# Two branch projections by seven block products, in two passes with the f32 sum kept in DRAM

## The edit

Branches a and c become units of seven block products like the others, with 4 contraction tiles in each product in place of 8. The stage is split into two passes over the eight column pairs: first g0 and a for every pair, with `mB + g0*ya` stored in f32 to a new DRAM tensor `mA`, then g2 and c for every pair, with `mA` loaded back. The gates have two weight homes each by the pair's parity, the two branches share two more, and the weights of the output projection have other homes and load times. The core of the diff:

```diff
+    mA = nc.dram_tensor("mA", [16, 128, NTOK], F32, kind="Internal").ap()
...
         def gate_sum(g, j):
 
-            a = {"r": (49648, 51184)[j % 2], "g1": 49648, "b": 51184, "g0": 41200, "g2": 48880}[g]
+            if g in ("a", "c"):
+                return [bf(43760 + i * 256, 256).rearrange("p (k n) -> p k n", k=4) for i in range(3)]
+            a = {"r": (49648, 51184)[j % 2], "g1": 49648, "b": 51184, "g0": 41200, "g2": 41200}[g]
             return [bf(a + i * 512, 512).rearrange("p (k n) -> p k n", k=8) for i in range(3)]
...
             def gate_product(dst, w, src, p, opens):
 
-                for k in range(8):
-                    y = t.matmul(in_parts(dst), w[:, k, :], src[:, :, k, p * 32:p * 32 + 32], start=opens and k == 0, stop=k == 7,
+                nk = w.shape[1]
+                for k in range(nk):
+                    y = t.matmul(in_parts(dst), w[:, k, :], src[:, :, k, p * 32:p * 32 + 32], start=opens and k == 0, stop=k == nk - 1,
                                  skip_group_check=not opens)
...
-                t.wait_ge(*g_in[gate_set(g, j)][u])
+                t.wait_ge(*raw_in(g, j)[u])
                 for p in range(2):
-                    ba.append(ring.take(t, "ga", u + (p,), (m_dve, ("y21",) + u + (p,)) if g == "b" else (m_act, ("s21",) + u + (p,))))
+                    ba.append(ring.take(t, "ga", u + (p,), (m_dve, ("y21",) + u + (p,)) if g in "abc" else (m_act, ("s21",) + u + (p,))))
...
-            def branch(name, src, w, j, freed):
-                for m, gi in pair_items(j):
-                    o, n = TG[gi]
-                    p = ring.take(t, "m" + name, (m, gi), (m_dve, (freed, m, gi)))
-                    nk = w.shape[2]
-                    for k in range(nk):
-                        x = t.matmul(p[:, 0:n], w[:, m % 2, k, :], src[:, k, o:o + n], start=k == 0, stop=k == nk - 1)
-                    x.then_inc(*m_pe(name, m, gi))
...
-                t.wait_ge(*wa_in[j % 2][j])
-                branch("a", aT, wa[j % 2], j, "ya")
+                gate_unit("a", j)
+            for j in range(8):
                 gate_unit("g2", j)
                 if j == 0:
                     t.wait_ge(*c_dve["c", NOWN - 1, 0])
                     t.wait_ge(*c_act["c", NOWN - 1, 1])
                     t.wait_ge(*c_act["cs", 0])
                     t.wait_ge(*c_dve["cs", 1])
-                t.wait_ge(*wc_in[j % 2][j])
-                branch("c", cT, wc[j % 2], j, "yc")
+                gate_unit("c", j)
...
-                if n == 0 and i % 4 == 0:
-                    t.wait_ge(*m_dve["m", 15, i // 4])
+                if n == 0 and i == 0:
+                    t.wait_ge(*m_dve["m", 14, 1])
...
+                    if g == "a" and j:
+                        a.wait_ge(*ma_out[m][2 * j - 2 + m])
+                    if g == "c":
+                        a.wait_ge(*(m_dve["m", 2 * j - 2 + m, 0] if j else ma_out[m][14 + m]))
...
-            def add_a(m, gi, x):
-                (o, n), y = TG[gi], prod[x % 2]
-                sigma_ready("g0", m, gi)
-                v.wait_ge(*m_pe["a", m, gi])
-                v.tensor_tensor(y[:, 0:n], sigma("g0", m)[:, o:o + n], bank("ma", m, gi)[:, 0:n], ALU.mult).then_inc(*m_dve("ya", m, gi))
-                if gi == GIS[0]:
-                    v.wait_ge(*mb_in[m % 2][m])
-                v.wait_ge(*m_dve["ya", m, gi])
-                z = kept_b[m % 2][:, o:o + n]
-                v.tensor_tensor(z, z, y[:, 0:n], ALU.add).then_inc(*m_dve("xa", m, gi))
-
-            def add_c(m, gi, x):
-                (o, n), y = TG[gi], prod[x % 2]
-                sigma_ready("g2", m, gi)
-                v.wait_ge(*m_pe["c", m, gi])
-                v.tensor_tensor(y[:, 0:n], sigma("g2", m)[:, o:o + n], bank("mc", m, gi)[:, 0:n], ALU.mult).then_inc(*m_dve("yc", m, gi))
-                v.wait_ge(*m_dve["yc", m, gi])
-                v.tensor_tensor(mT[:, m, o:o + n], kept_b[m % 2][:, o:o + n], y[:, 0:n], ALU.add).then_inc(*m_dve("m", m, gi))
-
-            for j in range(8):
-                gate_joins("g0", j, ("g2", j))
-                for x, (m, gi) in enumerate(pair_items(j)):
-                    add_a(m, gi, x)
-                gate_joins("g2", j, ("g0", j + 1) if j < 7 else None)
-                for x, (m, gi) in enumerate(pair_items(j)):
-                    add_c(m, gi, x)
+            v.wait_ge(*a_dve["a", 7, 2])
+            token_s1("a")
+            token_s2("a")
+
+            def times_gate(g, gate, j, m, half):
+
+                y = sigma_part(g, m, half)
+                v.wait_ge(*m_act[("s11", "s22", "s12")[m + (m == 1 and half == 0)], gate, j])
+                v.wait_ge(*m_dve[("c11", "c22", "c12")[m + (m == 1 and half == 0)], g, j, 1])
+                v.tensor_tensor(y, y, sigma_part(gate, m, half), ALU.mult).then_inc(*m_dve(g, 2 * j + m, half))
+
+            def plus_kept(g, j, m, half, x, y, z):
+
+                v.tensor_tensor(mT[:, 2 * j + m, :].rearrange("p (i n) -> p i n", n=128)[:, :, half * 64:half * 64 + x] if g == "c" else y,
+                                y, z, ALU.add).then_inc(*m_dve("m" if g == "c" else "xa", 2 * j + m, half))
+
+            def short_unit(g, gate, j, following):
+
+                joined(g, j, "c11", "gb", "p2", "e1", 0, 0)
+                times_gate(g, gate, j, 0, 0)
+                v.wait_ge(*mb_in[0][g, 2 * j])
+                v.wait_ge(*m_dve[g, 2 * j, 0])
+                plus_kept(g, j, 0, 0, 64, sigma_part(g, 0, 0), kept_part(0, 0))
+                joined(g, j, "c22", "ga", "p7", "e5", 1, 1)
+                if following:
+                    gate_sums(*following)
+                times_gate(g, gate, j, 1, 1)
+                joined(g, j, "c12", "gc", "p3", "e2", 1, 0)
+                times_gate(g, gate, j, 1, 0)
+                v.wait_ge(*mb_in[1][g, 2 * j + 1])
+                v.wait_ge(*m_dve[g, 2 * j + 1, 0])
+                whole = lambda x: x.rearrange("p (i n) -> p i n", n=128)
+                plus_kept(g, j, 1, 0, 128, whole(sigma(g, 1)), whole(kept_b[1]))
+                v.wait_ge(*m_act["s21", gate, j, 1])
+                if g == "a" and j:
+                    v.wait_ge(*ma_out[0][2 * j - 2])
+                for p in range(2):
+                    v.wait_ge(*m_pe["p4", g, j, p])
+                    v.tensor_tensor(sigma_part(g, 0, 1, p), sigma_part(gate, 0, 1, p), in_parts(bank("ga", g, j, p)), ALU.mult
+                                    ).then_inc(*m_dve("y21", g, j, p))
+                v.wait_ge(*m_dve["y21", g, j, 1])
+                plus_kept(g, j, 0, 1, 64, sigma_part(g, 0, 1), kept_part(0, 1))
+
+            for g, gate in (("a", "g0"), ("c", "g2")):
+                if g == "c":
+                    v.wait_ge(*c_dve["c", NOWN - 1, 0])
+                    v.wait_ge(*c_act["c", NOWN - 1, 1])
+                    v.wait_ge(*c_act["cs", 0])
+                    token_s1("c")
+                    token_s2("c")
+                for j in range(8):
+                    gate_joins(gate, j, (g, j))
+                    if j == 0:
+                        token_s4(g)
+                        token_s3(g)
+                    short_unit(g, gate, j, (gate, j + 1) if j < 7 else ("g2", 0) if g == "a" else None)
...
+            units = [(name, j) for pair in (("g0", "a"), ("g2", "c")) for j in range(8) for name in pair]
+            for x, (name, j) in enumerate(units):
+                g.wait_ge(*m_pe["p3", name, j, 1])
+                if x + 4 < len(units):
+                    (gates_in if name[0] == "g" else branch_in)(*units[x + 4])
...
+            for m in (1, 0):
+                s.dma_start(out=kept_b[m], in_=mB[m]).then_inc(*mb_in[m]("a", m))
+            for j in range(8):
+                for m in (1, 0):
+                    s.wait_ge(*m_dve["xa", 2 * j + m, 0 if m else 1])
+                    s.dma_start(out=mA[2 * j + m], in_=sigma("a", m)).then_inc(*ma_out[m](2 * j + m))
+                    if j < 7:
+                        s.dma_start(out=kept_b[m], in_=mB[2 * j + 2 + m]).then_inc(*mb_in[m]("a", 2 * j + 2 + m))
+                    else:
+                        s.wait_ge(*ma_out[m][m])
+                        s.dma_start(out=kept_b[m], in_=mA[m]).then_inc(*mb_in[m]("c", m))
+            for j in range(7):
+                for m in (1, 0):
+                    s.wait_ge(*m_dve["m", 2 * j + m, 0 if m else 1])
+                    s.wait_ge(*ma_out[m][2 * j + 2 + m])
+                    s.dma_start(out=kept_b[m], in_=mA[2 * j + 2 + m]).then_inc(*mb_in[m]("c", 2 * j + 2 + m))
```

More of the change, by code:

```diff
@@ L250, in gate_set @@
                 return (0, 2, 1)[(2 * j + (g == "b")) % 3]
-            return 0 if g == "g0" else 1
+            return j % 2
         def early(g):
@@ L257, in sums_key, with raw_in @@
         def sums_key(g):
-            return g if g == "b" else early(g)
+            return g if g in ("a", "b", "c") else early(g)
         def gate_raw(g, j):
```

(108 more changed lines are left out.)

## What the kernel has to compute

```python
h = x @ w_in
gates = sigmoid(h[..., :3 * D_MODEL]).reshape(B, T, 3, D_MODEL)
...
ya = spatial_gate(u, va, ...).reshape(B, T, 1024) @ w_proj_a
...
yb = (silu(h_g) * o) @ w_proj_b
...
yc = mem_attend(qm, mem_k, mem_v).reshape(B, T, 1024) @ w_proj_c
merged = gates[:, :, 0] * ya + gates[:, :, 1] * yb + gates[:, :, 2] * yc
x1 = standardize(ALPHA * x + merged @ w_out) * ln1_g + ln1_b
```

## Where the time went without the edit

| | before |
|---|---|
| time, median of 3 runs | 2545.07 us (2540.66 to 2547.26) |
| the profiled execution's own time | 2543.52 us |
| its span (slowest core; all: 2524.9 to 2542.0 us) | 2542.0 us |
| TensorE matmul busy (PE) | 2464.7 us, 97% |
| VectorE busy (DVE) | 1366.9 us, 54% |
| ScalarE busy (ACT) | 738.5 us, 29% |
| granted TensorE clock, mean of the slowest core | 0.990 |
| share of TensorE in the chain that ended last | 89% |

### Its profile

One profiled execution on the slowest core, in us unless ns is written; L12 is line 12 of the kernel. 1 busy time (PEld: TensorE's weight loads), 2 busy tenths in 40 slices (PEclk: granted clock), 3 DMA queues, 4 the chain that ended last, 5 costly groups with the idle time before them and its releaser, 6 DMA issues.

```text
span 2542.0 us, 51496 instructions; the slowest of 8 cores (2524.9 to 2542.0 us)
## 1 busy us (share of the span) xinstructions
PE 2464.7 (97%) x18155; PEld 1689.9 (66%) x18240; DVE 1366.9 (54%) x2734; ACT 738.5 (29%) x1609; POOL 268.8 (11%) x404
## 2 busy tenths in 40 slices
PE   6999999999999999999999999999999999999996
PEld 2488888777777555666666545757667575775762
DVE  1357767666444542655555468554444454454466
ACT  1354454433222124622222125202112021221324
POOL 1011111100000220100000200000000000000015
PEclk8999999999999999999999999999999999999998
DMA  9978677544556894864544871535444263443543
GB/s 158 196 146 209 166 176 175 120 93 73 115 110 131 172 161 73 149 129 94 110 96 94 172 178 18 97 62 88 73 77 76 38 113 63 80 69 69 88 96 149
DMA packets 68534, 289.50 MB, mean 114 GB/s; under 512 B 6912, under 2 KB 12160, under 8 KB 58688
## 3 DMA queue, kind: packets, MB, share of 16 engines
q0 software_dynamic: 49792, 210.49, 48.1%
q1 hardware_dynamic: 18496, 75.71, 8.3%
HBM read 446.83 MB, written 40.37 MB: 192 GB/s over the span
## 4 chain that ended last, share of the span: by engine, by line
PE 89%; DMA 3%; DVE 3%; issue 3%; ACT 1%; POOL 0%; DVEq 0%; ACTq 0%; POOLq 0%; SPq 0%
PE ps L870 23%; PE ps L632 19%; PE ps L920 13%; PE ps L578 5%; PE ps L546 5%; PE ps L845 5%; PE ps L680 5%; PE ps L522 2%; PE ps L717 2%; DMA arena<-xT_pre 2%; PE ps L782 1%; PE ps L692 1%; PE ps L864 1%; PE ps L624 1%; PE ps L511 1%
## 5 line engine op out<-in xcount | busy, mean ns | idle before, releaser
L870 PE MATMUL ps<-arena 128*128 128x288 bf16 x4704 | 577.2, 286 | 0.0
L926 ACT ACTIVATE arena<-ps 128x288 f32<-128x288 f32 (+5 forms) x731 | 315.7, 436 | 818.0 <-PE ps L870 388.8
L632 PE MATMUL ps<-arena 128*128 128x288 bf16 x4368 | 542.4, 287 | 9.0 <-ACT arena L926 4.9
L870 PEld LDWEIGHTS ps<-arena 128*128 128x128 bf16 x4704 | 460.2, 98 | 116.8
L632 PEld LDWEIGHTS ps<-arena 128*128 128x128 bf16 x4368 | 427.0, 98 | 124.3 <-issue 13.5
L920 PE MATMUL ps<-arena 128*128 128x512 bf16 x1547 | 339.9, 379 | 2.0
L920 PEld LDWEIGHTS ps<-arena 128*128 128x128 bf16 x1584 | 154.8, 98 | 186.0 <-issue 0.4
L1756 DVE TENSOR_TENSOR arena<-arena,ps 128x288 f32<-128x288 f32 x252 | 111.0, 453 | 294.8 <-PE ps L870 294.8
L1363 DVE TENSOR_TENSOR arena<-arena,ps 128x288 f32<-128x288 f32 x234 | 101.8, 452 | 247.2 <-PE ps L632 247.2
L1672 DVE TENSOR_TENSOR arena<-arena,ps 128x512 f32<-128x512 f32 x216 | 147.6, 687 | 151.4 <-PE ps L920 151.2
L578 PE MATMUL ps<-arena 128*128 128x256 bf16 x1152 | 137.6, 273 | 0.0
(11 more groups left out here) (203 smaller groups left out, 2606.1 us busy)
## 6 DMA issues: line engine op xcount, KB each, us to landing
arena<-w_gu POOLq DMA_DIRECT2D x88, 512.0 KB, 5.8
arena<-w_mix POOLq DMA_DIRECT2D x32, 1024.0 KB, 9.5
arena<-w_ret POOLq DMA_DIRECT2D x8, 2048.0 KB, 18.7
arena<-state SPq DMA_DIRECT2D x16, 1024.0 KB, 6.2
st_s<-arena SPq DMA_DIRECT2D x16, 1024.0 KB, 12.4
arena<-w_fd POOLq DMA_DIRECT2D x11, 896.0 KB, 14.3
mB<-arena SPq DMA_DIRECT2D x16, 576.0 KB, 10.3
arena<-mB SPq DMA_DIRECT2D x16, 576.0 KB, 5.1
```

The costliest lines, as they stand in the source:

```text
L632: y = t.matmul(in_parts(dst), w[:, k, :], src[:, :, k, p * 32:p * 32 + 32], start=opens and k == 0, stop=k == 7, skip_group_check=not opens)
L870: y = t.matmul(dst[:, 0:QT], w[:, k, :], src[:, k, :], start=opens and k == 0, stop=k == 7, skip_group_check=not opens)
L926: return a.activation(dst, src, AF.Copy)
```

## Forecast, written ahead of the run

TensorE was taken to bound the merge stage, with VectorE freeing banks too late. Sixteen longer steps (plus 68 us, gain included), the last tail (4) and stores (3) were to give 2618 us, range 2594 to 2640.

## Timing with the edit

Slower: a run takes 3.9% more time than it did.

| | before | after |
|---|---|---|
| time, median of 6 runs | 2545.47 us | 2641.93 us |
| ratio, 95% interval | | 1.0388 (1.0371 to 1.0404) |
| a profiled execution's own time, and its span | 2543.52, 2542.0 us | 2637.23, 2635.7 us |
| VectorE busy | 1366.9 us | 1428.2 us |
| mean granted clock of the profiled core | 0.990 | 0.981 |

One of the six executions of the changed kernel, the profiled one, took 6673.27 us (the others 2639.88 to 2650.61; the median counts it, the ratio doesn't), and all but one of the last experiment's were slowed too, so the rows of the changed kernel come from another execution of it (2637.23 us), and those of the last experiment from a core of the die that was not slowed. The spans differ by 93.7 us and the merge stages by 91.3: all but 2.4 us of the loss is there.

The account below looks back on a forecast made before the run.

Parts of the forecast that it names:

- The gain: Merge-stage branches: 56 matmuls take 6.86 us, not 7.75; 0.9 us less per step, some 14 us over the stage.
- The wait for the bank: Gate unit after each branch: TensorE waits 4.3 us for VectorE's product freeing the branch's first bank; sixteen times, 68 us.
- The wait for block 22 and the end: Branch's last matmul group waits some 0.9 us for block 22's joins; bare last tail before the output blocks adds 4 us.
- The store: First pass: store must land within some 11 us; such stores took 10.3 us at the median; 3 us allowed in all.
- the length of a step: Merge stage, gate unit plus branch: about 25.8 us in place of 21.5, sixteen times.
- The terms as I wrote them (68, 4 and 3 us): Merge stage: 68 us for sixteen longer steps, 4 us for the last tail, 3 us for stores in the first pass.
- The rival: Merge stage: gate unit's bank free long before, VectorE's tail hidden, only the gain left, 2532 us; faster by over 0.3%: 0.04.

Follow-up runs that it names:

- the last experiment: Changed kernel with the add over 1152 columns (L1627) and its waits moved behind the product (L1652) that frees the branch's first bank; 2601.19 us in one execution.

## Afterwards

### Why the prediction was wrong in its size and right in its direction

I forecast 2618 us (2594 to 2640); the kernel took 2641.93, 96.5 us more than before where I had 73. The main cause is that VectorE frees a PSUM bank too late in each step of the merge stage (62.6 us of waits of TensorE), and the second is the lower clock after each of these waits (25 us), which I had left out.

**The gain: right.** I said that a branch of 56 matmuls takes half of a gate unit's 13.72 us, 6.86 us in place of 7.75. In a step the 168 matmuls of a gate unit and a branch are 20.58 us at that rate, where a step took 21.52 before. With the late bank out of the way and only the wait of 0.91 us left, a step of the second pass took 21.87 us. The saving, some 15 us, is real, and is outweighed.

**The wait for the bank: right, and the main cause.** I said that VectorE frees the branch's first bank too late by 4.3 us in each step, since the branch is half as long as the units that this order of work was made for while VectorE's work behind it is longer. It is 4.15 us, fifteen times, 62.6 us in all. The ring hands out eight banks in strict turn and a unit takes six, so the gate unit's third bank is always the branch's first. With the product that frees the bank moved ahead of VectorE's weight sums and other joins, products and adds, and nothing else changed, the kernel took 2559.8 us instead of 2637.2: 77 of the 94 us that it was over the kernel before on that chip. The 62.6 us and the slow clock behind them both went, and 7.9 us of new waits came.

**The wait for block 22 and the end: right.** I said that the last 8 matmuls of a branch wait 0.9 us for VectorE's adds to block 22, and 4 us at the end of the stage; the trace has 0.91 sixteen times (14.5 us) and 5.3 us.

**The store: an allowance not needed.** I allowed 3 us for the store of the sum to DRAM, by the 10.3 us that stores of its size took to land before. Here they took 5.4 us at the median, and the changed kernel never waits for one; with the store left out it took 2632.5 us, hardly less. The store comes onto the path only when the long wait is gone: with the freeing product moved up, TensorE waited five times, 7.2 us, for ScalarE's copies, which stood behind the store.

**The step that failed: the length of a step, 25.8 us.** I added the waits to matmuls at the rate of the kernel before, as if TensorE went on at full clock after each one. Steps took 27.63 us. After the idle 4.15 us the granted clock goes down to 0.50 and the next matmuls run at half rate, which mostly costs 1.67 us, fifteen times, 25 us. With needless repeats of a product put into the wait, so that TensorE was never idle that long, the clock stayed at 1.00, the step fell to 25.96 us, and the profiled execution from 2637.2 to 2614.8 us, though the bank came free as late as before. The trace of the kernel before already showed it: after its one wait of 4.37 us in this stage the granted clock was 0.62 and 0.53, and beside the wait that step took 1.8 us more than the others.

What a step has at full clock beyond matmuls and waits, 0.3 us, is the end of the last matmul ahead of each wait. Matmuls follow each other every 0.1225 us, but one takes 0.29 us, so a stretch that ends in a wait lasts 0.16 us more than its count: 24 matmuls 3.10 us in place of 2.94. A step has two such ends, and 20.58, 0.91, 4.15 and 0.32 us add up to the 25.96 us measured.

**Errors that hid a part of it.** The terms as I wrote them (68, 4 and 3 us) add up to 75 us, not to the 73 of the forecast. Sixteen waits for the bank are one too many, 4.3 us, as the last branch is followed by the output blocks and I counted that tail apart. I also left out that a wait at the start of the old stage would go, with the slow clock after it, 6.2 us. Without the needless bank wait and store, and with this gain counted, the forecast would have stood lower still, so it came nearer to the measured time than its account deserved.

**The account of the stage.** Waits 82.4 us, clock 25.0, ends ahead of 32 waits 5.1; minus 15.0 for the shorter steps and minus 6.2 for the wait at the start of the old stage and the slow clock after it, which are gone. That is the 91.3 us by which the stage is longer. Behind the stage the clock falls once more after the 5.3 us: the first 49 matmuls of the output blocks took 12.59 us, later ones 10.74.

**The rival.** I gave as the strongest way to be faster that the bank was free long before and VectorE's work stays hidden, 2532 us. The bank is the one that I named. Even with the product moved up, and the first add moved behind it, the kernel stands at 2556.0 us, 0.55% over the kernel before: new waits of 11.0 us on a weight sum, 5.9 us behind the store and 6.4 us at the end take back more than the saved matmuls give. Whether another order of VectorE's work would win the 15 us stays open.

### What to carry to other kernels

When a unit on the bottleneck engine gets shorter, lay the helper engine's chain against the new length, up to the operation that frees a buffer: products by fewer multiplications cost vector work that holds banks, and half as long a unit has half the room to hide it. Put the operation that frees a bank ahead of those that only prepare or store. And price an idle stretch of TensorE of several microseconds with the clock that it loses after it: here 4.15 us of wait cost 5.8 in most steps.

### What the runs showed of the hardware

The clock's fall isn't steady in the wait. After 4.15 us idle it fell in all fifteen steps, mostly at 1.67 us each (from 1.37 us to 2.86, in a step of 28.82 us); after 2.68 us idle in six steps of fifteen, in the later ones every third; where TensorE waited 0.91 us in each step, and up to 2.2 us in a few, the clock of the stage was 1.00. A third less idle time thus saved nine falls of fifteen as well.

It paid to give TensorE useless work: 3.9 us of repeated matmuls in each wait made the kernel faster by 22 us (2637.2 to 2614.8).

The f32 add over 1152 columns took 1.36 us, the one over 576 columns 0.76. The Trainium skill, "VectorE: DVE Perf Modes", section "The TRN2 errata", gives (N + 151) / 0.96 ns for an f32 add of N columns, by which I estimate 1.357 us for 1152 and 0.757 us for 576; the trace agrees.
